# A two-layer hybrid trunk on eight cores: attention masks of the mixed stage on VectorE, another order of units in a slot, and layer 1's shift and scale made in the mixed stage of layer 0

## The diff under test

All masks of `d` go to VectorE. In a slot, the units are ordered anew: `fe` follows `zc`, masks stand after `zc` and `fe` (those of banks 0 to 2) and at the end (bank 3), `ok` stands before `fr`, `q4` and bank 3's scores, and GpSimd's gate has a unit of its own (`gated`) behind `ok`. Layer 0's mixed stage gets 12 modulation blocks in place of 4, in slots 3, 8, ..., 58; the last eight are layer 1's shift and scale. The output projection loses them and gets a sixth PSUM bank for its products.

```diff
-NMOD = 4
+NMOD = [12, 4]
+MODSTEP = [5, 5]
...
-                        it.md = [(1, 0, 512, 0)]
-                        it.mp = [(k, 0, it.w[k], (k - 1) * 512) for k in range(2, len(it.banks))]
+                        it.md = [(k, 0, it.w[k], (k - 1) * 512) for k in range(1, len(it.banks))]
...
             chunk(0)
-            phase(('os', 5), ('fs', 5), ('qk', 2))
+            phase(('os', 5))
+            phase(('fs', 5))
+            phase(('qk', 2))
             chunk(1)
-            mask()
-            phase(('at', 4), ('fe', 6))
+            phase(('at', 4))
             if prev:
                 put('value', prev)
+                normed.append(prev)
             chunk(2)
-            mask()
             if t < n or 0 <= t - 1 < n:
                 put('zc', (at(t), at(t - 1)))
-            phase(('fr', 5), ('q4', 2))
+            phase(('fe', 6))
+            mask()
+            phase(('ok', 4))
+            mask()
+            phase(('fr', 5))
+            phase(('q4', 2))
+            gated()
             chunk(3)
             mask()
-            phase(('ok', 4), ('y', 6))
-            mask()
-            if t % 5 == 3 and t // 5 < 4:
...
+            phase(('y', 6))
+            mods(t)
...
-    def mod_cols(q):
+    def mod_cols(l, q):
 
-        return 2048 + q * 256
+        return (l, 2048 + q * 256) if q < 4 else (1, (q - 4) * 256)
...
+                if l == 0:
+                    e.tensor_tensor(out=self.modT[1][:, 0:16, :], in0=self.modT[1][:, 0:16, :],
+                                    in1=bc(self.abT[1][:, 0:16].unsqueeze(2), [128, 16, 2]),
+                                    op=ALU.add).then_inc(s.m_mod.sem, 1)
+                    self.dve_scale(e, 1, s.m_mod.at(0, 5))
...
-            if not last and n % 4 == 0 and n // 4 < 8:
-                q = n // 4
-                if q >= 2:
-                    e.wait_ge(s.m_mm.sem, s.m_mm.at(0, q - 1))
-                e.dma_start(out=o.mblk[q % 2], in_=self.L[1]['ada_w'][:, q * 256:(q + 1) * 256].rearrange(
-                    "(k p) c -> p k c", p=128)).then_inc(s.ld_m[q % 2].sem, 16)
...
-        banks = (0, 1, 2, 3, 6)
+        banks = (0, 1, 2, 3, 6, 7)
...
-                if not last:
-                    self.pe_outp_mod(e, i)
```

More of the change, by code:

```diff
@@ L934, in attn_items @@
         self.ntypes.append(len({self.na_of[p] for p in qpairs if p}))
-        items, npt, nd, npl = [], 0, 0, 0
+        items, npt, nd = [], 0, 0
         for p in qpairs:
@@ L1055, in mask, with gated, mods @@
                 put('mask', x, k)
+        def gated():
+            while normed:
+                put('gated', normed.pop(0))
+        def mods(t):
+            nonlocal score
+            step, nq = MODSTEP[l], NMOD[l]
+            if t % step == 3 and t // step < nq:
+                put('mod', t // step)
+                score += 1
+            if t % step == 0 and 1 <= t // step <= nq:
+                put('turn', t // step - 1)
+                score += 1
+                if t // step == nq:
+                    put('gate', 0)
         def phase(*todo):
@@ L1131, in mix_moves @@
             moves.append((done[1] + 2, 'mask', 2))
-        for q in range(NMOD):
+        for q in range(NMOD[l]):
             moves.append((slot['mod', q - 1] + 1 if q else -7, 'mod', q))
@@ L1210, in sp_mix @@
                     e.wait_ge(t.qk.sem, t.qk.at(l, mods[x - 1].s + 1))
-                col = self.mod_cols(x)
-                e.dma_start(out=m.blk, in_=self.L[l]['ada_w'][:, col:col + 256].rearrange(
+                lw, col = self.mod_cols(l, x)
+                e.dma_start(out=m.blk, in_=self.L[lw]['ada_w'][:, col:col + 256].rearrange(
                     "(k p) c -> p k c", p=128)).then_inc(s.m_ld.sem, 16)
@@ L1563, in pool_mix @@
         e.tensor_copy(out=a.trib, in_=a.tri).then_inc(g.wx.sem, 1)
-        types = set()
         for u in self.units[l]:
[L1566 to L1576, removed]
-                    e.tensor_tensor(out=w, in0=w, in1=v.NB[ty % 2][:, 2 * it.hg:2 * it.hg + 2, m0:m0 + c1 - c0],
-                                    op=ALU.mult).then_inc(t.mp.sem, 1)
-            elif u.what == 'value':
+            if u.what == 'gated':
                 it = u.x
@@ L1867, in pe_outp @@
                     b = 2 * i + h
[L1868 to L1869 removed]
+                    if b >= 6:
+                        e.wait_ge(s.add.sem, s.add.at(l, b - 5))
                     for q in range(8):
[L1871 removed]
+                        mm = e.matmul(ps[banks[b % 6]], lhsT=o.yT[i % 3][:, q, :],
                                       rhs=o.W[wi][:, q, h * 512:(h + 1) * 512], start=(q == 0), stop=(q == 7))
                     mm.then_inc(s.mm.sem, 1)
[L1874 to L1875 removed]
         self.stage_end(e)
[L1878 to L1898 removed]
     def act_outp(self, e, l):
@@ L1912, in act_outp @@
                          func=AF.Copy).then_inc(s.yt.sem, 1)
-            q, r = divmod(n - 3, 4)
-            if not last and r == 0 and 0 <= q < 8:
-                e.wait_ge(s.m_mm.sem, s.m_mm.at(0, q + 1))
-                if q:
-                    e.wait_ge(s.m_tp.sem, s.m_tp.at(0, q))
-                e.activation(out=o.mrow, in_=ps[7][0:2, 0:256], func=AF.Copy).then_inc(s.m_row.sem, 1)
         self.stage_end(e)
@@ L1937, in dve_outp @@
                 e.wait_ge(s.mm.sem, s.mm.at(l, b + 1))
-                e.tensor_tensor(out=o.xo[n % 3][:, h * 512:(h + 1) * 512], in0=ps[banks[b % 5]],
+                e.tensor_tensor(out=o.xo[n % 3][:, h * 512:(h + 1) * 512], in0=ps[banks[b % 6]],
                                 in1=o.xt[n % 3][:, h * 512:(h + 1) * 512], op=ALU.add).then_inc(s.add.sem, 1)
-            q, r = divmod(n - 3, 4)
-            if not last and r == 0 and 0 <= q < 8:
-                e.wait_ge(s.m_tp.sem, s.m_tp.at(0, q + 1))
-                e.tensor_tensor(out=self.modT[1][:, 2 * q:2 * q + 2, :],
-                                in0=ps[7][:, 0:4].rearrange("p (j i) -> p j i", i=2),
-                                in1=bc(self.abT[1][:, 2 * q:2 * q + 2].unsqueeze(2), [128, 2, 2]),
-                                op=ALU.add).then_inc(self.s.m_mod.sem, 1)
-                if q == 7:
-                    self.dve_scale(e, 1, self.s.m_mod.at(0, 12))
         self.stage_end(e)
```

53 lines of the change are left out of this document (8 added, 45 removed).

## The computation

```python
def hybrid_layer(...):
    shift_l, scale_l, gate_l = jnp.split(jax.nn.silu(c) @ ada_w + ada_b, 3, axis=-1)
    h_l = rms_norm(x, norm_w) * (1.0 + scale_l[:, None, :]) + shift_l[:, None, :]
    pl = split_proj(h_l @ w_in)                     # one projection, four head groups
    a_l, a_c = gla_mixer(...)                       # A: gated linear attention, both directions
    b_l = fourier_mix(pl['b_v'], fnet_w)            # B: 2-D Fourier mixing
    c_l, c_c = swa_mixer(...)                       # C: windowed attention, mask |q - k| <= 128
    d_l, d_c = na_mixer(...)                        # D: 2-D neighbourhood attention with a bias
    y_l = concat([a_l * silu(a_g), b_l * silu(b_g), c_l * silu(c_g), d_l * silu(d_g)]) @ w_out
    x = x + gate_l[:, None, :] * y_l
```

## Baseline

| | |
|---|---|
| three runs, us | 2407.48, 2476.37, 2483.59; median 2476.37 |
| profiled execution, us | 2411.63 |
| its span, slowest core (0), us | 2410.1 (the cores: 2383.8 to 2410.1) |
| mixed stage of layer 0, us from the span's start | 592 to 1095 |
| mixed stage of layer 1 | 1912 to 2206 |
| output projection of layer 0 | 1251 to 1470 |
| TensorE, VectorE, ScalarE, GpSimd busy | 67%, 50%, 52%, 37% |

### Its profile

One profiled execution on the slowest core, in us unless ns is written; L12 is line 12 of the kernel. 1 busy time (PEld: TensorE's weight loads), 2 busy tenths in 40 slices (PEclk: granted clock), 3 DMA queues, 4 the chain that ended last, 5 costly groups with the idle time before them and its releaser, 6 DMA issues.

```text
span 2410.1 us, 44673 instructions; the slowest of 8 cores (2383.8 to 2410.1 us)
## 1 busy us (share of the span) xinstructions
PE 1622.1 (67%) x12084; PEld 914.2 (38%) x12244; DVE 1215.0 (50%) x3168; ACT 1246.2 (52%) x2617; POOL 890.1 (37%) x1144
## 2 busy tenths in 40 slices
PE   5399999990566666562838783499977266663647
PEld 1154445540334444341623331255545133332523
DVE  0156667763355557775832221267775134564732
ACT  1476677752565666663701112577756355663511
POOL 0124444455244447775040001134452334465101
PEclk8699999995676666665669897699988577776569
DMA  8424443316432223315047767433333722213267
GB/s 279 138 79 101 115 118 98 99 62 193 128 109 65 70 69 83 83 52 163 12 164 238 254 221 267 140 93 102 103 107 121 217 66 81 76 46 80 80 195 241
DMA packets 200324, 301.64 MB, mean 125 GB/s; under 512 B 46530, under 2 KB 152516, under 8 KB 194644
## 3 DMA queue, kind: packets, MB, share of 16 engines
q1 hardware_dynamic: 179524, 225.99, 31.9%
q0 software_dynamic: 20560, 72.79, 9.2%
HBM read 209.54 MB, written 85.89 MB: 123 GB/s over the span
## 4 chain that ended last, share of the span: by engine, by line
PE 42%; DMA 16%; issue 11%; ACT 10%; DVE 9%; POOL 7%; SPq 4%; DVEq 1%; POOLq 1%; ACTq 0%; another core or an unknown queue 0%
PE psb L616 17%; PE psb L1871 6%; ACT work L1383 4%; DMA work<-Ymix 4%; DMA work<-wp 4%; POOL work L1577 4%; DMA work<-xin 3%; PE psb L1275 3%; PE psb L598 2%; PE psb L1255 1%; PE psb L1695 1%; ACT work L671 1%; PE psb L1346 1%; PE psb L1679 1%; PE psb L1854 1%
## 5 line engine op out<-in xcount | busy, mean ns | idle before, releaser
L616 PE MATMUL psb<-work 128*128 128x512 bf16 (+2 forms) x2698 | 587.5, 377 | 16.3 <-ACT work L681 13.0
L616 PEld LDWEIGHTS psb<-work 128*128 128x128 bf16 x2752 | 272.1, 99 | 317.5 <-issue 29.7
L1383 ACT ACTIVATE work<-psb 128x1024 bf16<-128x1024 f32 (+2 forms) x334 | 293.0, 898 | 92.5 <-PE psb L1255 91.4
L1275 PE MATMUL psb<-work 128*128 128x65 bf16 x2300 | 128.3, 230 | 129.3 <-POOL work L1577 113.4
L1255 PE MATMUL psb<-work 64*128 64x256 bf16 (+1 forms) x1324 | 141.0, 317 | 105.5 <-DMA work<-Gs 70.7
L1871 PE MATMUL psb<-work 128*128 128x512 bf16 x775 | 192.4, 404 | 1.7 <-issue 0.4
L1467 DVE TENSOR_TENSOR work<-work 128x512 bf16<-128x512 bf16 x144 | 92.3, 642 | 191.2 <-ACT work L1383 191.0
L1938 DVE TENSOR_TENSOR work<-psb,work 128x512 f32<-128x512 f32 x100 | 69.2, 692 | 227.1 <-PE psb L1871 227.1
L1911 ACT ACTIVATE work<-psb 128x1024 bf16<-128x1024 bf16 x50 | 51.2, 1024 | 251.6 <-PE psb L1854 251.6
L671 ACT ACTIVATE work<-psb,keep 128x128 bf16<-128x128 f32 x488 | 174.7, 444 | 2.0 <-PE psb L598 2.0
L887 POOL TENSOR_TENSOR work<-work 128x384 f32<-128x384 f32 x54 | 59.5, 1102 | 311.7 <-DVE work L810 311.6
(11 more groups left out here) (176 smaller groups left out, 3406.2 us busy)
## 6 DMA issues: line engine op xcount, KB each, us to landing
work<-xin SPq DMA_DIRECT2D x68, 512.0 KB, 5.4
work<-X SPq DMA_DIRECT2D x50, 512.0 KB, 4.5
work<-wp SPq DMA_DIRECT2D x16, 1552.0 KB, 8.8
work<-ada_w SPq DMA_DIRECT2D x24, 1024.0 KB, 8.1
X<-work POOLq DMA_DIRECT2D x34, 512.0 KB, 7.0
work<-Aqkv SPq DMA_DIRECT2D x53, 256.0 KB, 3.4
work<-Ymix SPq DMA_DIRECT2D x50, 256.0 KB, 5.0
Gs<-work POOLq DMA_DIRECT2D x12, 1024.0 KB, 5.6
```

The lines of the kernel that those rows point to most:

```text
L616: mm = e.matmul(ps[2 + m % 4][:, 0:hi - lo], lhsT=p.hT[i % 3][:, q, :], rhs=p.W[:, q, lo:hi], start=(q == 0), stop=(q == 7))
L1275: mm = e.matmul(ps[4][:, o0:o0 + 65], lhsT=v.PT[(it.pt0 + k) % NPT][:, h, c0:c0 + 128], rhs=V[pslot(kt // 2)][:, kt % 2, hv * 66:hv * 66 + ...
L1383: e.activation(out=v.PT[b % NPT][:, :, 0:w], in_=self.ps4[:, i:i + 2, 0:w], func=AF.Exp).then_inc(t.ex.sem, 1)
```

## Expected

Mixed stages were taken as paced by the chain between engines, with TensorE waiting 152.0 us on GpSimd's masks and the decay behind them. 2411.63 - 97 + 38 - 45 = 2307.6, said as 2307 us; range 2240 to 2375.

## Timing with the edit

Run time went down by 5.6%.

| | before | changed |
|---|---|---|
| median of four runs, us | 2449.02 | 2283.24 |
| lowest run, us | 2407.48 | 2271.31 |
| profiled execution, us | 2411.63 | 2271.31 |
| its span, slowest core | 2410.1 (core 0) | 2269.8 (core 5) |

Two of the four runs before and one of the changed kernel's fell into a slower state, in which one die shows a lower granted clock than the other; the ratio, 0.944 (95% interval 0.9295 to 0.9584), is that of the other runs. The kernel is faster, and the time lies inside the range that was given. The forecast of 2307 us was for executions like the profiled one, which came out 36 us lower still.

The account below looks back on a forecast made before the run.

Parts of the forecast that it names:

- Masks and order together: Mixed stages: moving masks to VectorE removes 152 us of TensorE waits, less 41 and 14 remaining; gain 97 us.
- I cost the move itself at nothing: Mixed-stage slots: the new order of units, with masks after the triangle product and before the state update, costs 0 us.
- The waits that would remain: TensorE's value matmuls still wait for a d item's last mask on VectorE: 41 us in layer 0, 14 in layer 1.
- No wait for GpSimd in the mixed stages: Sign that the forecast is right: TensorE waits nowhere for GpSimd in the mixed stages.
- VectorE's 42.6 us more: Layer 0's mixed stage: VectorE takes over 58 masks at their old VectorE times, 42.6 us more work.
- Eight blocks at 38 us: Layer 0's mixed stage: eight added modulation blocks cost 4.57 us each on the chain, 38 us with a transpose and copy.
- Output projection, 45 us: Layer 0's output projection without its modulation blocks saves 45 us, between 35 and 49; the sixth PSUM bank gives nothing.
- rival 1: Mixed stages: the wait moves to VectorE whole, 2.74 us in each of 47 waits; about 2368 us, chance 0.18.
- rival 2: Mixed stages: no new wait appears and most of the blocks' matmuls hide; 2223 us, chance 0.08.
- rival 3: Output projection is held by its own loads, only half of 31.5 us comes back; 2337 us, chance 0.05.
- rival 4: Mixed-stage d slots: the state update waits behind two masks and an exponential, 5.4 us each; 2507 us, chance 0.05.
- The estimate by that rule: Layer 0: its 58 masks on VectorE, each held up by two thirds of a GpSimd instruction, make the sum 21 us worse.

Follow-up runs that it names:

- both taken back: Changed kernel with the masks of banks 2 and 3 on GpSimd and the old order of units, twelve blocks kept: 2372.40 us profiled, ratio 0.987 to before.

## Looking back

### Why the prediction came out

- **Masks and order together: 97 us predicted, 99 measured** (477.9 - 399.7 = 78.2 in layer 0, 256.2 - 235.4 = 20.8 in layer 1). The agreement of the sum is luck, that of two errors. *"I cost the move itself at nothing"* is the step that failed: the order is worth 33.5 + 12.3 = 46 us beside masks on VectorE, nearly all of it by the triangle product's place. The engine, on which all 97 were put, is worth 44.7 + 8.5 = 53 with the old order (with the new order first, the order is worth 32 and the engine 67). I had named the mechanism (the triangle no longer waits for the exponential of bank 1) and not priced it, though the earlier trace rows show VectorE idle 56.9 + 44.3 us ahead of its masks for ScalarE, and TensorE's 26.5 us behind that stood in the waits.
- **The waits that would remain, 41 and 14 us.** Leaving the masks out gave 13.7 and 12.1. In layer 1 the term holds, at the q and k products that I had queued behind the mask. In layer 0 it was three times too large: in the timeline above VectorE runs update, sum, reduction, mean and bank 3's mask without a pause, as I had it, but TensorE's value matmuls start only 0.56 us late behind that mask (at 992.53), where I had put 1.8; the two thirds that I counted as visible were a choice. Nor is this mask what is late next: the exponentials are, with 45.2 us. The split by stage (65 and 32 against 78.2 and 20.8) is off for both reasons.
- **No wait for GpSimd in the mixed stages:** none at a mask, but 4.5 and 17.8 us at the decay's low half remain, which waits for ScalarE itself.
- **VectorE's 42.6 us more:** the masks of layer 0's stage took 44.1 + 36.7 = 80.8 us instead of 37.8 + 25.5 = 63.3, so 17.5 more, and the update's second instruction gave 57.5 - 32.2 = 25.3 back (last section). VectorE's whole busy time grew by 1.3.
- **Eight blocks at 38 us:** 14.0 in the old order, 19.0 in the new. That the blocks' matmuls stand on the chain came out, as shown above; the size was twice too large, because one piece of the chain was taken for the price. Two of the eight stood in d slots of the finishing half (43 and 58); the slots behind them took 6.56 and 6.89 us; without the eight blocks they take 6.67 and 6.64 (medians over the cores).
- **Output projection, 45 us:** 46.4, with the sixth bank at nothing. What is late there now is the Ymix load, as given: 52.4 us in 18 waits, with the first at 27.0 (59.4 in 10).

```profile
PE psb L1848 <- DMA work<-Ymix: 52.4, 18, 27.0
```

- **The sum:** -104 predicted and -133 measured in the three stretches. Of the 29 between, 24 are the blocks (38 against 14.0 on the way before, both taken back, changed), 4 masks and order with 1.8 that layer 1 gained from the way's first step, 1 the output projection.
- **The rivals.** In the old order the wait moved to VectorE in part, but to the triangle (33.4 us, 26.5 before) and to q and k (27.8, 9.3 before), and only 4.3 us of it stand at a mask; in the new order 10.0 do (rival 1). All hid except 26 us of masks and 19 of blocks (rival 2). The output projection gave its full share (rival 3). The state update behind the masks did not set the slot (rival 4): in the timeline above the update follows the masks at once, and TensorE's waits in layer 0 hold none for it.

The Trainium skill (SBUF — State Buffer, Who interferes with whom) says that a VectorE instruction with two SBUF inputs contends with a GpSimd instruction that reads SBUF. The traces agree: of the 120 second instructions of the state update before, 46 ran beside a GpSimd instruction of over 0.9 us and took 1.19 us in the mean, the other 74 took 0.48 (worked out from the trace of core 0). The estimate by that rule was 21 us worse, and this loss did not come: on VectorE the masks took less than before, not more (738 and 447 ns, where it had been 821 and 640). Of GpSimd's instructions of over 0.9 us, 8 are left in the two mixed stages, where there were 86.

### What to carry to other kernels

In an engine that works in order, ask of each instruction that waits what stands behind it. Here a mask that waited for its exponential held up the product behind it, and moving one line gave 36 to 43 us over the two mixed stages, where the move of the masks to another engine gave 53 to 67. A piece on the chain of waits is not a price: blocks with pieces of 3.5 to 5.2 us there gave 2.4 each when eight were taken away, and by its slot a block cost anything from nothing to some 4 us, the most beside another block's turn. When two edits come together, make the square of runs before crediting either.

### What was not expected of the hardware

With the masks gone from GpSimd, VectorE's own masks and the state update's second instruction are quicker by a tenth to nearly a half. The prediction expected this of the update, but costed the masks at their old times. Groups by form in layer 0's mixed stage of the changed kernel (1476: masks; 1529: second instruction of the state update), to be read against 821, 640 and, for the update, 859 ns before:

```profile
L1476 DVE TENSOR_TENSOR work<-work 128x1024 bf16<-128x1024 bf16 x62 | 44.1, 738 | 4.0 <-ACT work L1392 3.5
...
L1476 DVE TENSOR_TENSOR work<-work 128x512 bf16<-128x512 bf16 x87 | 36.7, 447 | 10.1 <-ACT work L1392 8.6
...
L1529 DVE TENSOR_TENSOR work<-work 128x256 bf16<-128x256 f32 x68 | 32.2, 474 | 7.1
```

```profile
L1520 DVE TENSOR_TENSOR work<-work 128x256 bf16<-128x256 f32 x67 | 57.5, 859 | 7.7 <-DVE work L1517 0.9
```

(the second fence is the kernel before). It seems to be a matter of what meets, more than of the engine's load: with the masks on GpSimd but in the new order, where they fall elsewhere in the slot, the update's second instruction took 504 ns over the whole run, against 773 with the old order.

The granted clock of layer 0's mixed stage, a mean over stretches at 1.2 and 2.4 GHz, rose from 0.68 to 0.80; TensorE was busy 306 of 503 us there before and 320 of 449 now. How much of the 64 us the clock gave and how much the waits, no run here separates.
